# A three-block forward pass on one core: other orders of the products by stage, and the scatter products put singly between the first products of a build unit

### What is the reference?

```
def peer_ffn(x, w_q, sub_keys, u, v):
    q = (x @ w_q).reshape(B, S, PEER_HEADS, 2, PEER_HALF)
    s = jnp.einsum('bshpc,hpnc->bshpn', q, sub_keys)
    s1, i1 = lax.top_k(s[..., 0, :], 16)
    s2, i2 = lax.top_k(s[..., 1, :], 16)
    cand_s = s1[..., :, None] + s2[..., None, :]
    cand_i = i1[..., :, None] * 128 + i2[..., None, :]
    top_s, pos = lax.top_k(cand_s, 16)
    idx = take_along_axis(cand_i, pos)
    gate = jax.nn.softmax(top_s, axis=-1)
    hid = jnp.einsum('thkd,td->thk', u[idx], x)
    a = gelu(hid) * gate
    return jnp.einsum('thk,thkd->td', a, v[idx])
```

### Which lines change?

- `feature_apart` takes a lag: the low product of a chunk stands so many high products behind. The lag is 3 in both feed-forward layers and 1 in the early stage.
- `rows_product` does the low activations, the high ones and then the low weights for the first tile of tokens, and then for the second.
- `late_unit` does high and low product of each chunk in turn and waits for the split at the start of the half.
- In the build the eight scatter products stand one by one between the first eight products of the unit.
- The `mix` pairs use banks 6, 4, 5, 7 instead of 4, 5, 6, 7.
- On ScalarE some roundings, decays, copies and exponentials change places.

```
-    out += [(f"mix{p}", 4 + p, 3) for p in range(4)] + ...
+    out += [(f"mix{p}", (6, 4, 5, 7)[p], 3) for p in range(4)] + ...
...
+            def high_then_low(lag):
+                for step in range(4 + lag):
+                    if step < 4:
+                        yield step, True
+                    if step >= lag:
+                        yield step - lag, False
+
+            def feature_apart(dst, phase, e, i=0, after=None, n=S, lag=3):
+                for half in range(2):
+                    pe.wait_ge(*half_rounded(phase, e, i, half))
+                    for c, is_high in high_then_low(lag):
...
+                        if is_high:
...
+                            mm(dst[:, 0:2 * n], high_weights(phase, e, half, cols), h[:, k, :, 0:n],
+                               start=k == 0, stop=False, skip_group_check=True)
+                        else:
+                            if c == 0:
+                                pe.wait_ge(*half_split(phase, e, i, half))
+                            last = mm(dst[:, 0:n], low_weights(phase, e, half, cols), h_hi[:, k, 0:n],
+                                      start=False, stop=k == KC - 1, skip_group_check=True)
...
-            def feature_tokens(dst, phase, e, i, n):
+            def feature_tokens(dst, phase, e, i, n, between):
...
-                        by_high(dst[:, 0:n], high_weights(phase, e, half, slice(c * P, (c + 1) * P)),
-                                (h_hi[:, k, 0:n], h_lo[:, k, 0:n]), k == 0)
+                        for part, x in enumerate((h_hi, h_lo)):
+                            mm(dst[:, 0:n], high_weights(phase, e, half, slice(c * P, (c + 1) * P)), x[:, k, 0:n],
+                               start=k == part == 0, stop=False, skip_group_check=True)
+                            if half == 0:
+                                between(2 * c + part)
...
             rows_product:
-                                (lhs[0][:, cols], lhs[1][:, cols]), first, swap=True)
-                    pe.wait_ge(*half_split(phase, e, i, h))
-                    for t in range(NT):
-                        cols = slice(t * P, (t + 1) * P)
+                                (lhs[1][:, cols], lhs[0][:, cols]), first, swap=True)
+                        if t == 0:
+                            pe.wait_ge(*half_split(phase, e, i, h))
                         last = by_low(bank(f"{n}_{2 * t + h}")[:], low_weights(phase, e, h, slice(0, HALF)),
...
-                            feature_apart(bank(f"early{q}"), phase, q, i, n=T)
+                            feature_apart(bank(f"early{q}"), phase, q, i, n=T, lag=1)
...
+                def scatter(j, step):
+                    name, n, part = f"G{j % 3}", step // 2, 1 - step % 2
+                    if step == 0:
+                        pe.wait_ge(*before_turn(name, j // 3))
+                        pe.wait_ge(ev("one_hot"), j + 1)
+                    last = mm(bank(name)[:, n * P:(n + 1) * P], OH1_parts[:, j % 2, n, :, part],
+                              OH2[:, j % 2, n, :], start=part == 1, stop=part == 0, skip_group_check=True)
+                    if step == 7:
+                        last.then_inc(*fills(name))
...
-                        scatter(g, i)
                         c = i * BUILD_UNITS + g
                         pe.wait_ge(*before_turn(f"build{c % 2}", c // 2))
-                        feature_tokens(bank(f"build{c % 2}"), "peer_build", g, i, T)
+                        feature_tokens(bank(f"build{c % 2}"), "peer_build", g, i, T, lambda step: scatter(c, step))
...
             late_unit:
-                        pe.wait_ge(*half_rounded(phase, at % 4, at // 4, half))
+                        pe.wait_ge(*half_split(phase, at % 4, at // 4, half))
...
-                        pe.wait_ge(*half_split(phase, at % 4, at // 4, half))
-                        for c in range(4):
-                            k = 4 * half + c
...
             ScalarE, norm_final:
-                follow("l2_token", 0)
+                    follow("l2_token", 0, 0, (t,))
                 for t in range(NT):
+                    follow("l2_token", 1, 0, (t,))
...
-                    follow("l2_token", 1, 0, (t,))
...
             ScalarE, mixer2:
+                follow("l2_token", KC + 1)
                 act.wait_ge(*unit_used("l2_token", KC + 1))
...
-                follow("l2_token", KC + 1)
...
-                            if p == 6:
-                                decay_exp(2 * (e % 2) + half)
-                    mix_used(p)
+                            if e == 13:
+                                decay_exp(2 * half)
+                                decay_exp(2 * half + 1)
+                    if p != 10:
+                        mix_used(p)
                     recurrent(p)
+                    if p == 10:
+                        mix_used(p)
...
             ScalarE, experts: the copies of the selection (sel0, sel1) stand ahead of
             follow(...) of unit 68, the first rounding of peer_q moves into norm_late
-                    for t, after in enumerate((24, 58)):
+                    for t, after in enumerate((24, 59)):
                         (keys_as_floats)
-                    for t, after in enumerate((32, 58)):
+                    for t, after in enumerate((32, 62)):
                         (top_exp)
```

More of the change, by code:

```diff
@@ L207, in bank_turns @@
     out += [(f"tok_{k}", k, 1) for k in range(4)] + [("tok4", 4, 1), ("tok5", 5, 1)]
-    out += [(f"mix{p}", 4 + p, 3) for p in range(4)] + [(f"gates{p}", 4 + p, 4) for p in range(2)]
+    out += [(f"mix{p}", (6, 4, 5, 7)[p], 3) for p in range(4)] + [(f"gates{p}", 4 + p, 4) for p in range(2)]
     out += [("same0", 2, 1), ("same1", 3, 1), ("nssk0", 0, 1), ("nssk1", 1, 1), ("nssk2", 2, 1)]
@@ L825, in feature @@
                         between()
-            def feature_apart(dst, phase, e, i=0, after=None, n=S):
+            def high_then_low(lag):
[8 more added lines that the diff above has]
+                    for c, is_high in high_then_low(lag):
+                        k, cols = 4 * half + c, slice(c * P, (c + 1) * P)
+                        if is_high:
+                            if after is not None and k % 2 == 0:
+                                pe.wait_ge(*read_out(f"hT{after}_{k // 2}"))
+                            mm(dst[:, 0:2 * n], high_weights(phase, e, half, cols), h[:, k, :, 0:n],
[5 more added lines that the diff above has]
+                                      start=False, stop=k == KC - 1, skip_group_check=True)
+                    last.then_inc(halves_used, 1)
+            def feature_tokens(dst, phase, e, i, n, between):
                 for half in range(2):
@@ L1602, in norm_final, with norm_late @@
                         follow("l2_token", 3)
-            def norm_late(n, gain, name=None):
+            def norm_late(n, gain, name):
                 high(n, gain)
@@ L1979, in experts @@
                     for q in range(2):
-                        follow("peer_q", 2 * q, i)
-                        if i == q == 0:
+                        if i or q:
+                            follow("peer_q", 2 * q, i)
+                        else:
                             root(6)
@@ L2028, in experts @@
                               ACT.Copy, scale=GATE_UNIT).then_inc(ev("gate_high"), 1)
+                    follow(phase, at % 4, at // 4)
+                    act.wait_ge(*unit_used(phase, at % 4, at // 4))
+                    A(chunk(GATED + u), bank(f"early{u % 4}")[:, T:2 * T], ACT.Copy).then_inc(ev("early_low"), 1)
+                    if u >= 1:
+                        activated(u - 1)
+                    for t, after in enumerate((24, 59)):
+                        if u == after:
+                            act.wait_ge(ev("top_diff"), t + 1)
+                            A(IF[:, t, :, :, :].rearrange("p h k c -> p (h k c)"),
+                              I16[:, t * 256:(t + 1) * 256].bitcast(U32), ACT.Copy).then_inc(ev("keys_as_floats"), 1)
+                    for t, after in enumerate((32, 62)):
+                        if u == after:
+                            act.wait_ge(ev("top_diff"), t + 1)
+                            A(TS[:, t, :, :], TS[:, t, :, :], ACT.Exp,
+                              scale=stat[:, 6 + t:7 + t]).then_inc(ev("top_exp"), 1)
                 activated(EARLY - 1)
@@ L2104, in _ @@
             mixer0()
[L2105 removed]
+            norm_late(1, "ffn0_norm", "ffn0_head")
             ffn(1, "ffn0")
[L2107 removed]
+            norm_late(2, "conv_norm", "sc_head")
             short_conv()
[L2109 removed]
+            norm_late(3, "ffn1_norm", "ffn1_head")
             ffn(3, "ffn1")
```

43 lines of the change are left out of this document (2 added, 41 removed).

### What does the profiler show before the change?

The page is one execution under the profiler, slowest core; times in us unless marked ns, Lnnn a source line. Parts: engine busy times, 40 slices in busy tenths (PEclk is TensorE's granted clock), DMA queues, the critical chain, the costliest instruction groups (busy, mean ns, idle before and its releaser), DMA issues.

```text
span 1621.6 us, 31369 instructions
## 1 busy us (share of the span) xinstructions
PE 1603.8 (99%) x10758; PEld 1470.8 (91%) x10758; DVE 1009.1 (62%) x2240; ACT 962.2 (59%) x1917; POOL 1117.8 (69%) x895
## 2 busy tenths in 40 slices
PE   8999999999999999999999999999999999999999
PEld 8898888889988888799998999989999999999998
DVE  2985432334343323756443398988888788889997
ACT  5664755555465555666653777776555566666664
POOL 8455899998989999887654699999999711112110
PEclk9999999999999999999999999999999999999999
DMA  6233455555545555454352466657888888888995
GB/s 237 96 130 118 156 195 184 191 188 166 188 163 191 192 184 193 157 186 140 130 196 80 142 214 216 205 197 235 262 274 265 276 285 290 271 306 301 332 333 176
DMA packets 104257, 333.98 MB, mean 206 GB/s; under 512 B 12144, under 2 KB 26672, under 8 KB 103888
## 3 DMA queue, kind: packets, MB, share of 16 engines
q1 hardware_dynamic: 94304, 294.53, 53.6%
q0 software_dynamic: 9696, 37.91, 7.4%
q10 hardware_dynamic: 144, 0.08, 0.0%
HBM read 324.38 MB, written 7.47 MB: 205 GB/s over the span
## 4 chain that ended last, share of the span: by engine, by line
PE 83%; POOL 5%; issue 5%; DVE 4%; ACT 2%; DMA 0%; POOLq 0%; SPq 0%; DVEq 0%; ACTq 0%
PE bank L793 21%; PE bank L835 11%; PE bank L798 10%; PE bank L1499 10%; PE bank L840 6%; POOL w_lo L700 5%; PE bank L1505 5%; PE banks_and L793 4%; PE banks_and L1499 3%; PE banks_and L798 2%; PE banks_and L1505 2%; PE bank L1478 2%; PE bank L772 1%; PE banks_and L1389 1%; ACT w_hi L1559 1%
## 5 line engine op out<-in xcount | busy, mean ns | idle before, releaser
L700 POOL TENSOR_TENSOR w_lo<-ring,w_hi 128x512 fp32r<-128x512 f32 x802 | 1037.2, 1309 | 216.3 <-ACT w_hi L1559 182.6
L1559 ACT ACTIVATE w_hi<-ring 128x512 fp32r<-128x512 f32 x1058 | 660.7, 630 | 498.5 <-PE bank L798 263.2
L835 PE MATMUL bank<-h_high_and_low,w_hi 128*128 128x512 f32 (+1 forms) x1280 | 335.2, 383 | 0.3 <-ACT w_hi L1559 0.3
L793 PE MATMUL bank<-h_high_and_low,w_hi 128*128 128x256 f32 (+1 forms) x2192 | 308.2, 283 | 0.6 <-ACT arena L1868 0.6
L793 PEld LDWEIGHTS bank<-h_high_and_low,w_hi 128*128 128x128 f32 x2192 | 276.4, 192 | 3.7 <-issue 1.8
L835 PEld LDWEIGHTS bank<-h_high_and_low,w_hi 128*128 128x128 f32 x1280 | 220.8, 189 | 25.5 <-DVE h_high_and_low L2127 1.4
L840 PEld LDWEIGHTS bank<-h_high_and_low,w_lo 128*128 128x128 f32 x1280 | 192.6, 189 | 22.0 <-POOL w_lo L700 2.0
L840 PE MATMUL bank<-h_high_and_low,w_lo 128*128 128x256 f32 (+1 forms) x1280 | 198.6, 277 | 0.5 <-POOL w_lo L700 0.5
L1499 PE MATMUL bank<-A_high_and_low,w_hi 128*128 128x448 f32 x768 | 198.6, 367 | 0.0
L2905 DVE TENSOR_TENSOR w_lo<-ring,w_hi 128x512 fp32r<-128x512 f32 x256 | 176.1, 689 | 30.2 <-ACT w_hi L1559 20.3
L798 PE MATMUL bank<-h_high_and_low,w_lo 128*128 128x256 f32 (+1 forms) x1096 | 172.8, 280 | 0.3 <-POOL w_lo L700 0.3
(11 more groups left out here) (454 smaller groups left out, 2193.1 us busy)
## 6 DMA issues: line engine op xcount, KB each, us to landing
ring<-stream SPq DMA_DIRECT2D x529, 512.0 KB
spill<-mask_parts SPq DMA_DIRECT2D x56, 112.0 KB
XN<-spill SPq DMA_DIRECT2D x56, 112.0 KB, 6.0
arena<-branch_w POOLq DMA_DIRECT2D x1, 3072.0 KB, 12.4
X<-x SPq DMA_DIRECT2D x2, 512.0 KB, 4.0
arena<-kv_w SPq DMA_DIRECT2D x1, 1024.0 KB, 7.0
out<-X SPq DMA_DIRECT2D x4, 256.0 KB, 2.1
arena<-row POOLq DMA_DIRECT2D x1, 512.0 KB, 6.4
```

Of the source, the lines that this page charges most:

```text
L700: nc.gpsimd.tensor_tensor(w_lo[:, hs, :], ring[:, slot(phase, e), k * HALF:(k + 1) * HALF], w_hi[:, hs, :].bitcast(F32), ALU.subtract) \
L793: mm(dst, a, b, start=start and n == 0, stop=False, skip_group_check=True)
L835: mm(dst[:, 0:2 * n], high_weights(phase, e, half, slice(c * P, (c + 1) * P)), h[:, k, :, 0:n], start=k == 0, stop=False, skip_group_check ...
L1559: A(w_hi[:, half_slot(phase, e, k), :], ring[:, slot(phase, e), k * HALF:(k + 1) * HALF], ACT.Copy).then_inc(rounded, 1)
```

### How long did it take before?

| | |
|---|---|
| median of 3 runs | 1623.44 us |
| the profiled execution | 1623.38 us, its span 1621.6 us |
| granted TensorE clock | 1.00 of full speed over the span |
| TensorE busy (products; weight loads) | 1603.8 us; 1470.8 us |
| VectorE, ScalarE, GpSimd busy | 1009.1, 962.2, 1117.8 us |
| moved by DMA | 333.98 MB, mean 206 GB/s |

### What did the forecast say?

TensorE was taken as the bound, 99% busy with one weight load per product, GpSimd pacing the early stage. 23.7 - 4 + 0.7 - 2 - 0.7 - 0.5 = +17.2 us gave 1640.6 us, range 1627 to 1649.

### Faster or slower?

The kernel now needs 1.4% more time.

The changed kernel takes 1644.89 us (median of four runs, 1643.70 to 1646.22); the kernel before took 1623.20 beside it (1622.75 to 1623.86). The ratio is 1.0135, its 95% interval 1.0122 to 1.0148: slower by 1.35%. The profiled execution took 1645.13 us, its span is 1643.4.

A forecast was written before the change was run, and what follows sets the result against it.

The forecast's parts named there:

- The sign: Whole kernel: slower, by 1.1%; chances slower 0.89, faster 0.08, same 0.03.
- the early stage: Early stage: moved exponential and keys bring VectorE's last reduction about 2 us earlier, -2 us (-3.3 to +1); lag 1 no gain.
- The price of the crossing: Build: going into fp16 and back costs 0.0604 us, seven more crossings in each of 56 units, +23.7 us.
- Rivals (a) and (b): Build: (a) fp16 load hides, pair 0.20, 1628 us, chance 0.13; (b) single crossings cost nothing, 1613.5 us, chance 0.07.
- The hand-over: Build to late stage: low weights needed 0.83 us earlier, VectorE's split and low activations not ready in time, +0.7 us.
- The late order: Late stage: high and low products in turn, a pair 0.312 us instead of 0.316, -4 us (between -12 and +7).
- Rival (c): Late stage: takes the dear neighbours or its earlier wait bites, +7 instead of -4, 1652 us, chance 0.08.
- The mix bank: Mix: first pair moved from bank 4, still read by ScalarE, to bank 6, ends the wait at 691.17, -0.7 us.
- The decays: Mix: decays moved one unit later, ending the stall at 734.71, -0.5 us.
- The row products: Row products: low weights asked two products earlier, delay in token stage given back by ScalarE, 0 (-0.7 to +0.5).
- Both feed-forward layers: Both ffn: a lag of 3 gives the same order as before, 0.

The follow-up runs named there:

- experiment 1: Changed kernel with the eight scatter products back in a block, all other edits kept: 1619.85 us beside 1621.67 for the kernel before, ratio 0.9989.
- experiment 2: Kernel before with only the scatter products placed singly between the unit's first eight products: 1648.90 us beside 1621.67, ratio 1.0166.
- experiment 3: Changed kernel with the scatter products in twos behind every second product, four crossings a unit instead of eight: 1632.93 us, one run.
- experiment 4: Changed kernel, scatter products single, each one's moving operand widened from 128 to 512 columns (gates wrong): 1692.64 us, one run.
- experiment 5: Changed kernel with scatter products widened from 128 to 512 columns, in a block ahead of the unit (gates wrong): 1687.49 us, one run.
- experiment 8: Kernel before with two edits alone, the late order with its wait and the mix pairs' banks: 1618.39 us beside 1622.89, ratio 0.9977.
- experiment 6: Changed kernel with the scatter block, second tile's keys and exponential back after unit 58 (from 59 and 62): 1619.17 us, one run.
- experiment 10: Changed kernel with the scatter block, early stage's lag 3, keys and exponential after unit 58: 1619.34 us beside 1622.14, ratio 0.9982.
- experiment 11: Kernel before with late order, mix banks and the new order of the row products: 1619.79 us, one run.
- experiment 9: Kernel of experiment 7 timed again: median 1618.79 us of 11 runs, seven at 1617.28 to 1620.28, four at 1624.52 to 1627.64.
- experiment 7: Changed kernel with the scatter block, exponential at unit 62, early stage's lag 3 again instead of 1: 1625.63 us, one run.

### Why the forecast held, point by point

**In short.** The sign and the largest term were right by their mechanism. The sum without the start is 6.7 us over the forecast, most of it in the early stage, whose step failed. Part of the nearness is luck: the 2.05 us of the start are in the measured difference and in no term of the forecast. Without them the forecast of 1640.6 would stand against about 1647, near the range's upper end of 1649.

**The price of the crossing** was the right mechanism and 5% low. Seven crossings in 56 units were to cost 23.7 us at 0.0604; they cost 56 x 0.447 = 25.0, 0.064 each. A pair takes 0.23 (forecast 0.228). Experiments 1 and 2 put the whole loss on it, experiment 3 shows that it goes by the number of crossings, and experiments 4 and 5 show its larger part to be the FP32 load that a short product can't hide. Rivals (a) and (b) fall: no pair is near 0.20, and no two loads are ahead.

**The hand-over** was forecast at +0.7. Measured: 0.65 instead of 0.11 between the last product of the build and the first of the late stage, and 0.12 more in the stage (-2.43 against the -2.55 of experiments 1 and 8), +0.67 in all. In experiment 1 VectorE's low activations are ready at 1288.81, 0.3 ahead of the first late product.

**The late order** was forecast at -4 and gives -2.55. The term that was mis-sized is the pair, 0.312 against 0.3134. Its parts were the other way round from what I chose: the high product takes the dear interval (0.2135, not 0.203) and the low the cheap one (0.0999, not 0.109). The earlier trace rows had it: the first high product behind a low one took 0.22, the first low one behind a high one 0.10, and in turn every product is such a first one. The sum came near by luck, since both readings lie between the same bounds. Rival (c) falls: no wait shows in the stage behind its first product.

**The early stage** is the step that failed: forecast -2, measured +1.1. (a) I took VectorE's 2.28 us as gained. The exponential moved with its two table loads of 1.28 us, and VectorE needs ScalarE's copies of unit after unit, so the wait came back as 0.51 + 1.41; the transposes are 0.3 us earlier against the stage's start. (b) I priced a stand of TensorE at its own length. In the profiled execution the granted clock fell to 0.50 after 2.31 us: the six transposes took 1.20 us from the first to the next product instead of 0.63, and the last four units 0.87 more. In five kernels of this study TensorE stood 2.27 to 2.37 us there, counting the changed one, and in four of the five the clock fell, at once or about a microsecond later; in no profile with a stand of 1.15 to 1.46 did it. The mean clocks of the other executions say the same: the changed kernel has 0.999 in two of four (1645.13 and 1646.22 us, the others 1643.70 and 1644.65), experiment 1 less than 1.000 in seven of eleven (median 1620.27, the other four 1619.02), and all 24 executions of the experiments with the short stand (2, 6, 8, 10, 11) have 1.000. So the 2.31 us make the fall likely and not certain, and it costs about 1.2 to 1.6 us. (c) That my 2 us are nearly to be had, experiment 9 shows: 1.7 us where the normalization took 0.31 us and the stand was 1.36. With lag 1 and the exponential at 62 it took 1.26 to 1.35 us in five profiles.

**The mix bank**: -0.7 forecast, and the wait with what it cost the next product is worth 0.82 (-0.72 and the -0.09 or -0.10 of the mix, which lie in its first interval), in experiment 8 too. **The decays**: -0.5 forecast, nothing measured. Experiment 8, with the old place, shows the same stall, so the wait's last part isn't the decays but GpSimd's split. I had read the releaser one step too far back. The split took 2.27 us in all three profiles and the one ahead of it about 3.28, instead of 1.29, each beside a long instruction of VectorE (a product of 2.13 us, a scan of 2.79). That these lengthen the splits is inferred from their place; no run moved them. **The row products**: 0 forecast with an upper bound of +0.5, +0.43 measured, and experiment 11 gives it to the order alone. The longest wait is 0.64 (671.17) where the earlier trace rows had 0.35; it has moved three half units on, while experiment 11, without ScalarE's earlier rounding, has it in the old place with 0.58. ScalarE's earlier rounding only moved it. **Both feed-forward layers**: 0 forecast, within 0.04 measured.

**Sum.** 25.0 + 0.67 - 2.55 + 1.12 - 0.81 + 0.43 = 23.9, against a forecast of 17.2. The 6.7 us between are 1.3 of the crossings, 1.5 of the late order, 3.1 of the early stage, 0.4 of the row products and 0.4 of mix bank and decays together. The medians stand 21.7 apart; the interval of the ratio allows 19.8 to 24.0.

### What carries over to other kernels?

Between FP32 and fp16 products each crossing into fp16 and back had a price here, 0.064 us, and the busy share doesn't show it: lay short products of another type in one run, or make them as long as the load behind them. An order that wins a wait of one engine is worth what the last engine of the chain arrives earlier, so follow the moved instruction's own cost (here two table loads) to its next reader. A stand of TensorE near 2.3 us cost more than its length in most executions.

### What did the hardware show beside that?

**One VectorE instruction, 0.31 to 6.61 us.** The same product of 128x128 in SBUF took 0.31, 0.83, 1.20, 1.30 and 6.61 us in five profiles, each time while GpSimd ran split behind split. The 13 profiles of this study have one rule in common: it begins within a split and ends 0.14 to 0.16 us after the end of a split. In twelve of them that is the split in which it began, so its length is what was left of that split plus 0.15: 0.16 left gives 0.31 (experiment 9), 0.68 gives 0.83 (experiment 6), 1.14 gives 1.30 (experiment 1). In experiment 7, with 0.19 left, it is the fifth split after that. The Trainium skill, "SBUF — State Buffer", section "SBUF: two separate sides", says that VectorE with two SBUF inputs and GpSimd exclude each other for a whole instruction. The 13 profiles agree. The other direction fits too: the split of 729.97 ends 1.15 us after VectorE's product beside it. That the waiting engine can be passed over five times is seen in experiment 7 and not in the page. What decides that stays open: experiments 7 and 9 run the same kernel, and in both the instruction began 0.16 to 0.19 us before a split's end. No run varied the place by itself. That the four long executions of experiment 9 are this case is inferred from their time and clock; they weren't profiled.
